# A Strassen-style decoder block in FP32R parts: whole keys and values in the store, two value products exchanged, xi panels in banks 2 and 3

### What is the reference?

```python
def mixer_block(x, ...):
    h = rmsnorm(x, g_mix)
    za, zb, zc, zg = jnp.split(h @ w_in, IN_SPLITS, axis=-1)
    ya = chunked_spatial_gating(gelu(za), a_ln_g, a_ln_b, a_ws, a_bs) @ w_branch_a   # layernorm of v, tril(W_s) v
    yb = short_gated_conv(zb, b_conv) @ w_branch_b     # gb, gc, xi = split(zb): gb * conv3(gc * xi)
    yc = multiscale_pool(zc, c_wg, c_scale) @ w_branch_c
    gates = sigmoid(zg.reshape(nb, s, 3, D) + b_gate)
    return x + (gates[:, :, 0] * ya + gates[:, :, 1] * yb + gates[:, :, 2] * yc) @ w_o

def cross_attention(x, mem, g_x, g_m, w_q, w_kv, w_o):
    q = (rmsnorm(x, g_x) @ w_q).reshape(nb, s, 4, 256)
    k, v = jnp.split(rmsnorm(mem, g_m) @ w_kv, 2, axis=-1)
    p = softmax(q . k / 16)                            # per head, 256 memory tokens
    return x + (p . v) @ w_o
# then swiglu_ffn and a final rmsnorm; x is 512 x 1024, mem 256 x 1024, all float32
```

### Which lines change?

The stored keys and values are kept in float32 as one tile each, stored by SyncE and not by ScalarE, and split into high and low parts after they have come back. The values tile lies at 120 KiB (the stored vh was at 112, vl at 120), the keys tile at 144. The product A22 is done ahead of S3. The sum b11 - b12 is formed ahead of the sums of weights. Both xi panels are accumulated in banks 2 and 3 (before: the first in 0 and 1, the second in 2 and 3). The places of the high and low parts in the lists of ScalarE and VectorE follow. For the prediction: gth is at 96 KiB and gtl at 112, four buffers of 4 KiB each.

```diff
-S3 = GC[1] + 1
-A22 = S3 + 1
-XI0 = A22 + 1
+A22 = GC[1] + 1
+S3 = A22 + 1
+XI0 = S3 + 1
...
-    kv_store = nc.dram_tensor("kv_store", (4, P, KT * M), F32).ap()
+    kv_store = nc.dram_tensor("kv_store", (2, P, KT * M), F32).ap()
...
-    kht = at("kht", 144, [KT, M], F32R)
-    klt = at("klt", 152, [KT, M], F32R)
+    keys = at("keys", 144, [KT, M])
+    values = at("values", 120, [MT, D])
+    keys_again = at("keys_again", 104, [KT, M])
...
-            sp.dma_start(a21[:], weights[S3 - 2]).then_inc(pair_here, 16)
-            sp.dma_start(a22[:], weights[A22 - 2]).then_inc(pair_here, 16)
+            sp.dma_start(a21[:], weights[A22 - 2]).then_inc(pair_here, 16)
+            sp.dma_start(a22[:], weights[S3 - 2]).then_inc(pair_here, 16)
+            sp.wait_ge(v_scaled, 4)
+            sp.dma_start(kv_store[1], values[:].rearrange("p a b -> p (a b)")).then_inc(values_stored, 16)
+            sp.wait_ge(k_scaled, 4)
+            sp.dma_start(kv_store[0], keys[:].rearrange("p a b -> p (a b)")).then_inc(keys_stored, 16)
...
-                    copy(vh[:, mt, half * S:(half + 1) * S], bank[b][:], scale=small(RM + mt)).then_inc(vh_ready, 1)
-
-            def k_hi(n):
-                act.wait_ge(k_scaled, n + 1)
-                copy(kht[:, 2 * n:2 * n + 2, :], bank[n][:].rearrange("p (t m) -> p t m", t=2)).then_inc(kh_ready, 1)
+                    copy(values[:, mt, half * S:(half + 1) * S], bank[b][:], scale=small(RM + mt)).then_inc(v_scaled, 1)
...
-            k_hi(0)
...
-            k_hi(1)
...
-            v_hi(1)
...
-            k_hi(2)
-            k_hi(3)
-            act.wait_ge(vh_ready, 4)
-            act.wait_ge(vl_ready, 4)
-            for i, part in ((2, vh), (3, vl)):
-                act.dma_start(kv_store[i], part[:].rearrange("p a b -> p (a b)").bitcast(F32)).then_inc(v_kept, 16)
+            t_hi(0, 0, 0, 1)
             v_gelu(0, 6)
             v_gelu(1, 7)
-            act.wait_ge(kh_ready, 4)
-            act.wait_ge(kl_ready, 4)
-            for i, part in ((0, kht), (1, klt)):
-                act.dma_start(kv_store[i], part[:].rearrange("p a b -> p (a b)").bitcast(F32)).then_inc(k_kept, 16)
-            act.wait_ge(sums_formed, 2)
+            act.wait_ge(sums_formed, 3)
             halves_hi(s1h, a21, (sums_hi, sums_hi))
-            t_hi(0, 0, 0, 3)
             act.wait_ge(ws_masked, 4)
             copy(wsh[:], wsr[:]).then_inc(wsh_ready, 1)
             split_hi_halves(GC[1])
-            act.wait_ge(k_kept, 32)
...
-            split_hi_halves(S3)
             t_hi(3, 3, 2, 8)
+            split_hi_halves(A22)
+            act.wait_ge(keys_stored, 16)
             for m in range(2):
                 hold(m, (value_part, 4), u_snap, 0)
-            split_hi_halves(A22)
+            split_hi_halves(S3)
             v_gelu(2, 2)
             v_gelu(3, 3)
+            v_square(2)
+            v_square(3)
+            split_hi(XI0)
+            v_normed_hi(2)
+            v_normed_hi(3)
             act.wait_ge(value_out, 4)
             for m in range(2):
                 hold(m, (panel_done, S3 + 1), u_snap, 0)
-            v_square(2)
-            v_square(3)
-            split_hi(XI0)
             u_gelu(2, 0)
             u_gelu(3, 1)
-            v_normed_hi(2)
-            v_normed_hi(3)
             u_gelu(0, 6)
             u_gelu(1, 7)
...
-            for i, part in enumerate((kh, kl, vh, vl)):
-                act.dma_start(part[:].rearrange("p a b -> p (a b)").bitcast(F32), kv_store[i]).then_inc(kv_back, 16)
+            act.dma_start(keys_again[:].rearrange("p a b -> p (a b)"), kv_store[0]).then_inc(kv_back, 16)
+            act.dma_start(values[:].rearrange("p a b -> p (a b)"), kv_store[1]).then_inc(kv_back, 16)
...
             split_hi(Q0 + 1)
+            act.wait_ge(kv_back, 32)
+            copy(kh[:], keys_again[:]).then_inc(kv_hi, 1)
+            copy(vh[:], values[:]).then_inc(kv_hi, 1)
             q_hi(0)
...
-            def v_lo(half):
-                for mt in range(MT):
-                    b = (6 if half == 0 else 4) + mt
-                    dve.wait_ge(vh_ready, 2 * half + mt + 1)
-                    cs = slice(half * S, (half + 1) * S)
-                    lo_scaled(vl[:, mt, cs], bank[b][:], small(RM + mt), vh[:, mt, cs]).then_inc(vl_ready, 1)
-
             def k_scale(n):
                 dve.wait_ge(panel_done, K0 + n + 1)
                 dve.wait_ge(spread_m_read, 1)
-                V.tensor_tensor(bank[n][:], bank[n][:], rstd_m[:], ALU.mult).then_inc(k_scaled, 1)
-
-            def k_lo(n):
-                dve.wait_ge(kh_ready, n + 1)
-                lo(klt[:, 2 * n:2 * n + 2, :], bank[n][:].rearrange("p (t m) -> p t m", t=2),
-                   kht[:, 2 * n:2 * n + 2, :]).then_inc(kl_ready, 1)
+                V.tensor_tensor(keys[:, 2 * n:2 * n + 2, :], bank[n][:].rearrange("p (t m) -> p t m", t=2),
+                                rstd_m[:].rearrange("p (t m) -> p t m", t=2), ALU.mult).then_inc(k_scaled, 1)
...
             k_scale(2)
-            v_lo(1)
+            k_scale(3)
+            b11, b12, b21, b22 = (quarter(q) for q in range(4))
+            dve.wait_ge(hl_ready, KT)
+            V.tensor_tensor(b11, b11, b12, ALU.subtract).then_inc(sums_formed, 1)
             split_lo_halves(GC[0])
...
-            k_lo(2)
-            k_scale(3)
...
+            t_lo(0, 0, 0)
+            dve.wait_ge(pair_here, 32)
+            V.tensor_tensor(a11[:], a11[:], a21[:], ALU.add).then_inc(sums_formed, 1)
             for m in range(2):
                 add_held(m, (panel_done, A12 + 1), 0, p1_snap, 6)
-            k_lo(3)
-            dve.wait_ge(pair_here, 32)
-            V.tensor_tensor(a11[:], a11[:], a21[:], ALU.add).then_inc(sums_formed, 1)
-            dve.wait_ge(sums_formed, 1)
+            dve.wait_ge(sums_formed, 2)
             V.tensor_tensor(a21[:], a21[:], a22[:], ALU.add).then_inc(sums_formed, 1)
-            dve.wait_ge(hl_ready, KT)
-            V.tensor_tensor(b11, b11, b12, ALU.subtract).then_inc(sums_formed, 1)
             centre(0)
-            dve.wait_ge(sums_formed, 2)
+            dve.wait_ge(sums_formed, 3)
             halves_lo(s1l, a21, s1h, sums_hi, 0, sums_lo)
-            dve.wait_ge(v_kept, 32)
-            t_lo(0, 0, 0)
             centre(1)
...
+            dve.wait_ge(values_stored, 16)
             t_lo(1, 2, 3)
...
-            split_lo_halves(S3)
             t_lo(3, 3, 2)
+            split_lo_halves(A22)
             for m in range(2):
                 add_held(m, (value_part, 4), 4, u_snap, 2)
-            split_lo_halves(A22)
+            split_lo_halves(S3)
             centre(2)
             centre(3)
-            dve.wait_ge(value_held, 8)
-            for m in range(2):
-                add_held(m, (panel_done, S3 + 1), 2, p5_snap, 0)
-            split_lo(XI0)
-            dve.wait_ge(value_out, 6)
-            V.memset(yp[:, :, 0:4], 0.0).then_inc(pad_ready, 1)
             variance(2)
             variance(3)
-            for m in range(2):
-                add_held(m, (panel_done, A22 + 1), 6, u_snap, 6)
+            split_lo(XI0)
             normed(2)
             normed(3)
             normed_lo(2)
             normed_lo(3)
+            dve.wait_ge(value_held, 8)
+            for m in range(2):
+                add_held(m, (panel_done, S3 + 1), 2, p5_snap, 0)
+            for m in range(2):
+                add_held(m, (panel_done, A22 + 1), 6, u_snap, 6)
+            dve.wait_ge(value_out, 6)
+            V.memset(yp[:, :, 0:4], 0.0).then_inc(pad_ready, 1)
             split_lo(XI0 + 1)
...
-                V.tensor_tensor(y[:, 4:4 + S], bank[2 * n + t][:], gcv[:, i, :], ALU.mult).then_inc(cx_ready, 1)
+                V.tensor_tensor(y[:, 4:4 + S], bank[2 + t][:], gcv[:, i, :], ALU.mult).then_inc(cx_ready, 1)
...
+            for part, whole, high, low in ((0, keys_again, kh, kl), (1, values, vh, vl)):
+                dve.wait_ge(kv_hi, part + 1)
+                lo(low[:], whole[:], high[:]).then_inc(kv_lo, 1)
...
-            pe.wait_ge(kl_ready, 2)
+            pe.wait_ge(k_scaled, 2)
             value_product(0, *of_panel(A11), plain(0, 0), start=True, done=panel_done)
-            pe.wait_ge(vl_ready, 2)
+            pe.wait_ge(v_scaled, 2)
             value_product(6, *of_panel(A12), plain(4, 0), start=True, done=panel_done)
-            fm_panel(GC[0], h_hi, h_lo, first_tile, [(vl_ready, 4)] * 2, first=4)
-            pe.wait_ge(kl_ready, 4)
+            fm_panel(GC[0], h_hi, h_lo, first_tile, [(v_scaled, 4)] * 2, first=4)
+            pe.wait_ge(k_scaled, 4)
             pe.wait_ge(gtl_ready, 1)
...
-            pe.wait_ge(value_held, 6)
-            pe.wait_ge(gtl_ready, 3)
-            value_product(0, *of_panel(S3), summed(1), done=panel_done)
             pe.wait_ge(gc_ready, 4)
             pe.wait_ge(gtl_ready, 4)
             value_product(6, *of_panel(A22), summed(3), start=True, done=panel_done)
-
```

(48 more changed lines are left out.)

### What does the profiler show before the change?

One profiled execution on the slowest core, in us unless ns is written; L12 is line 12 of the kernel. 1 busy time (PEld: TensorE's weight loads), 2 busy tenths in 40 slices (PEclk: granted clock), 3 DMA queues, 4 the chain that ended last, 5 costly groups with the idle time before them and its releaser, 6 DMA issues.

```text
span 882.7 us, 13646 instructions
## 1 busy us (share of the span) xinstructions
PE 866.6 (98%) x5348; PEld 782.2 (89%) x5348; DVE 674.8 (76%) x855; ACT 440.6 (50%) x673; POOL 92.6 (10%) x104
## 2 busy tenths in 40 slices
PE   9997989999999999999999999999999999999997
PEld 7995878999999999988888888899999999988885
DVE  6697869897776697765456465899888888789977
ACT  6763663465544444532234332555554455467555
POOL 0121111111121111014200045000000000000000
PEclk9998999999999999999999999999999999999999
DMA  9959869889988888382221113213222333367522
GB/s 344 399 199 356 241 105 246 246 267 258 253 241 232 242 227 213 131 346 96 96 96 48 49 54 137 96 48 134 105 95 95 100 118 102 99 247 239 191 95 96
DMA packets 29760, 154.09 MB, mean 175 GB/s; under 512 B 3137, under 2 KB 3265, under 8 KB 17473
## 3 DMA queue, kind: packets, MB, share of 16 engines
q1 hardware_dynamic: 19024, 106.57, 33.3%
q0 software_dynamic: 8944, 35.65, 18.6%
q10 hardware_dynamic: 1744, 11.22, 3.3%
HBM read 147.14 MB, written 40.37 MB: 212 GB/s over the span
## 4 chain that ended last, share of the span: by engine, by line
PE 92%; DVE 3%; ACT 2%; issue 2%; DMA 1%; POOL 0%; SPq 0%; POOLq 0%; DVEq 0%; ACTq 0%
PE psum L1935 30%; PE psum L1936 30%; PE psum L1937 30%; DMA pack<-first 1%; ACT blk L568 0%; PE psum L1969 0%; PE psum L2368 0%; PE psum L2241 0%; DVE blk L1202 0%; DVE psum L1877 0%; DVE fol L1202 0%; PE psum L1982 0%; PE psum L1985 0%; PE psum L1988 0%; ACT wh L568 0%
## 5 line engine op out<-in xcount | busy, mean ns | idle before, releaser
L1935 PE MATMUL psum<-th,w7h 128*128 128x256 f32 x504 | 143.0, 284 | 0.0
L1937 PE MATMUL psum<-th,w7l 128*128 128x256 f32 x504 | 142.9, 284 | 0.0
L1936 PE MATMUL psum<-tl,w7h 128*128 128x256 f32 x504 | 142.9, 283 | 0.0
L1202 DVE TENSOR_TENSOR wl<-raw,wh 128x2048 fp32r<-128x2048 f32 (+1 forms) x40 | 75.7, 1909 | 32.7 <-ACT wh L568 32.7
L1935 PEld LDWEIGHTS psum<-th,w7h 128*128 128x128 f32 x504 | 96.9, 192 | 0.1
L1936 PEld LDWEIGHTS psum<-tl,w7h 128*128 128x128 f32 x504 | 96.9, 192 | 0.0
L1937 PEld LDWEIGHTS psum<-th,w7l 128*128 128x128 f32 x504 | 96.9, 192 | 0.0
L1935 PE MATMUL psum<-gth,blk 128*128 128x256 f32 x256 | 72.7, 284 | 0.2 <-ACT gsnap L568 0.2
L1936 PE MATMUL psum<-gtl,blk 128*128 128x256 f32 x256 | 72.6, 284 | 0.0
L568 ACT ACTIVATE blk<-raw 128x1024 fp32r<-128x1024 f32 (+1 forms) x38 | 46.4, 1236 | 48.9 <-PE psum L1937 23.3
L568 ACT ACTIVATE snap<-psum 128x256 f32<-128x256 f32 x72 | 27.6, 383 | 83.3 <-PE psum L1937 76.9
(11 more groups left out here) (320 smaller groups left out, 2390.4 us busy)
## 6 DMA issues: line engine op xcount, KB each, us to landing
raw<-weights SPq DMA_DIRECT2D x60, 1024.0 KB, 4.9
fo_sums<-fo POOLq DMA_DIRECT2D x10, 1024.0 KB, 7.3
fo_sums<-fo POOLq DMA_DIRECT2D x10, 768.0 KB, 11.6
sums<-w_sums SPq DMA_DIRECT2D x5, 1024.0 KB, 8.2
fo_sums<-fo_sums POOLq DMA_DIRECT2D x10, 512.0 KB, 14.7
raw<-fo_sums SPq DMA_DIRECT2D x10, 512.0 KB, 4.9
more<-fo_sums SPq DMA_DIRECT2D x10, 512.0 KB, 5.1
raw<-weights SPq DMA_DIRECT2D x5, 768.0 KB, 7.9
```

The costliest lines, as they stand in the source:

```text
L1202: return V.tensor_tensor(dst, v, f32(hi), ALU.subtract)
L1935: nc.tensor.matmul(dst, lh, rh, start=start, stop=False, **kw)
L1936: nc.tensor.matmul(dst, lh, rl, start=False, stop=False, **kw)
L1937: return nc.tensor.matmul(dst, ll, rh, start=False, stop=stop, **kw)
```

### What were the times without the change?

| | before |
|---|---|
| time, median of 3 runs | 886.44 us (885.42 to 886.52) |
| profiled execution: time / span | 884.4 us / 882.7 us |
| TensorE busy | 866.6 us (98%) |
| VectorE busy | 674.8 us (76%) |
| ScalarE busy | 440.6 us (50%) |
| chain that ended last, share of TensorE | 92% |
| DMA | 154.09 MB, mean 175 GB/s |

### What did the forecast say?

TensorE, busy 98% of the span, was taken to bound the kernel. Terms of 5.9 + 1.4 + 2.3 = 9.6 us, less 0.3 us for new small waits, gave 877.1 us, range 875.6 to 880.6 us.

### Faster or slower?

The kernel now needs 1.3% less time.

The changed kernel takes 873.93 us (median of 4 runs, 873.69 to 874.0); the kernel before took 885.93 us beside it (4 runs, 884.71 to 886.52). The ratio is 0.9866, 95% interval 0.9849 to 0.9883: faster by 12.0 us (10.4 to 13.4). The profiled executions are 884.4 and 873.69 us, their spans 882.7 and 871.9 us: 10.7 us before rounding.

The account below looks back on a forecast made before the run.

Parts of the forecast that it names:

- 0.3 us held back: Allowance for new small waits of TensorE, taken off the predicted gain: 0.3 us.
- the stall: TensorE's gap before the first summed value product, behind the store of vl: 5.9 us idle, 1.4 us low clock.
- the two short waits: TensorE waits for u_snap (1.2 us) and the low part of the first xi panel (1.1 us): 2.3 us gained.
- The first step: Removing TensorE's gap before the first summed value product gives back 5.9 us idle and 1.4 us low clock.
- The second step: Hiding TensorE's waits for u_snap and the first xi panel under other matmuls gains 2.3 us.
- What was expected of the exchange: A22 between the short waits, xi panel in banks read early: both hide under 5.5 us of matmuls, gaining 2.3 us.
- The rival that was named: Stores on SyncE delay second gc panel some 10 us, TensorE waits: about 888.5 us; chance of slower 0.03.

### Why the time fell by 12.0 us, and where the prediction missed it

The kernel fell from 885.93 to 873.93 us. The prediction was 877.1 us with a range of 875.6 to 880.6 us: a gain of 9.6 us, less 0.3 us held back, from a median of 886.44 us. The direction was right and both mechanisms that it named (the stall behind the store, the two short waits) were there. What failed were the sizes of their terms and the number that they were taken from. The 3.2 us between 877.1 and 873.93 us are 0.5 us on the stall, 0.6 us on the short waits, 0.3 us held back for nothing, and 1.8 us because waits read in one execution were subtracted from the median of others.

**The main cause is a store that landed too late.** In the kernel before, ScalarE issued the stores of the high and low part of the values at 65.4 and 65.7 us. The low part of the first token sum goes into the buffer of the stored high part, and VectorE waits for both stores before it writes there; the second landed at 80.5 us, and VectorE stood 5.00 us for it. TensorE stood 6.1 us and then lost 1.6 us at 1.2 GHz (matmuls of 512 columns 0.427 us apart in place of 0.227). With the whole tiles alone, without the new product order and banks, the kernel took 877.12 us, 8.2 us below the kernel before. The runs split the mechanism:

- With the new order and banks and the four parts stored as before, the kernel took 881.74 us.
- With whole tiles stored at the old time by ScalarE and the old wait, it took 877.68 us; with each tile stored twice in that arrangement, 880.7 us. So a second megabyte ahead of the end of the wait costs about 3 us.
- With the store at 58 us in place of 64 us, issued by SyncE and ahead of the load of the second gc panel, and still the old wait, it took 874.07 us: the earlier issue, with its new queue and company, is worth 3.6 us.
- Without that wait, 873.93 us: with an early store, the wait and the low part's place behind it cost next to nothing.

With the wait kept, one store in place of two ahead of it (3.0 us) and an issue 6 us earlier (3.6 us) thus carry most of the gain of the whole tiles; about 1 us is left, for the work of VectorE and ScalarE that is gone and for stores that leave at 64.0 us and not at 65.4 us; neither was tested alone. The prediction had put the gain down to the buffer being free of the store and to the low part's earlier place in the list; neither is needed, since with the wait and the later place put back the kernel was as fast, within a microsecond. Whether a free buffer alone, beside a late store, would have done as well was not tried.

The record holds a cheaper candidate. The times from issue to landing of the two stores in the kernel before are:

```profile
kv_store<-vh ACTq DMA_DIRECT2D x1, 1024.0 KB, 12.4
kv_store<-vl ACTq DMA_DIRECT2D x1, 1024.0 KB, 14.8
```

The high part had thus landed at 77.8 us, 2.7 us before the low part, and only its buffer was about to be overwritten. A wait for that store alone would by these numbers have ended 2.7 us earlier, an estimate that no run tested.

**The first step, the stall, was mis-sized by 0.5 us.** The prediction gave 5.9 us for standing still and 1.4 us for the low clock, from busy time by stretches. The start-to-start distances give 6.14 and 1.62 us. A stretch cut at a round number leaves out the parts of the stall beside it, and a count of matmuls is whole.

**The second step, the two short waits, was mis-sized by 0.6 us.** The prediction took 1.2 and 1.1 us from the list of waits. From start to start they cost 1.48 and 1.44 us: the list gives the idle time behind the modelled end of the last matmul (its bar is 0.39 us, the next starts after 0.227 us), and the first matmul after a wait is another 0.1 us slow. With the order and banks alone the span fell by 2.5 us and the median by 3.5 us (1.9 to 4.5). What was expected of the exchange was right, and its condition too: with the products exchanged and the xi panels in the old banks the kernel took 882.44 us, because the first xi panel then stood 5.7 us for banks 0 and 1.

**The 0.3 us held back for new waits were not needed.** The copies back and the splits before the attention gave no wait of TensorE: its list after holds only four entries, two at the start and two far behind the change, and everything from 148.98 us of the kernel before to its end came 10.7 us earlier.

**The largest part of the miss is the number that the terms were taken from.** With both steps at their measured size and nothing held back the sum is 10.7 us (7.8 and 2.9), which is what the spans of the profiled executions differ by; the medians differ by 12.0 us, and from the 886.44 us of the prediction by 12.5 us. The profiled execution of the kernel before took 884.4 us; the one after took 873.69 us with a median of 873.93 us. The prediction took from a median what it had read in an execution 2.0 us below it, though both numbers stood in the table. Where ordinary executions of the kernel before lose that further time was not seen, and the cause stays open. The length of the low clock is a candidate: in the traces here it cost 1.4 to 3.0 us behind standstills of 2.7 to 6.2 us. In the kernel with whole tiles stored late and once, time and clock do go together: the executions with a mean granted clock of 0.997 took 878.2 and 878.4 us, those with 0.998 and 0.999 both took 877.1 us. In the kernel before they don't: its executions beside the experiments all have 0.995 or 0.996 and lie between 884.0 and 885.9 us. And the kernel with whole tiles and the old order has no long stall and scatters by 1.4 us too.

**The rival that was named, the second gc panel late behind the stores, did not come but was near.** After the change that panel landed at 76.7 us, 12.7 us after its issue, and ScalarE stood 3.4 us for it; its low part ended at 80.1 us and TensorE came at 81.08 us. In a profiled execution of the kernel with the wait put back the panel landed at 78.6 us and TensorE did wait 1.0 us there.

### What carries over to other kernels?

Where a buffer is reused behind a store, follow the landing and not the issue, and ask which stores the wait counts: issuing early (3.6 us, with another queue), and storing a value once and splitting it after it comes back (3.0 us), paid here with the wait left in place. A wait of TensorE is best priced from start to start, against the distance at full rate, including the matmuls at low clock that follow; and the profiled execution should be set beside the median before its waits are taken from the median. A product moved into a gap needs a bank pair that is free at its new place, and so does whatever follows the product that it displaced.

### What did the runs show of the hardware?

The time at the low clock did not follow the length of the standstill. Standing 5.1, 5.8, 6.1 and 6.2 us, TensorE afterwards lost 3.0, 1.4, 1.6 and 1.8 us, and even 2.7 us of standing was followed by 1.7 us of loss, while 1.2 to 1.4 us cost only the slow first matmul (0.1 to 0.2 us). What it followed is how long TensorE worked before the granted clock rose again: 6.1, 2.8, 3.3 and 3.6 us behind the restart in the four long cases, and about half of that is lost. Behind the 2.7 us standstill the clock was still 1.00 for the first 0.7 us of work (78.3 to 79.0 us) and 0.50 from 79.1 to 82.4 us, so it fell after the restart:

```profile
78.30:79.00 0.70, 0.70 (x3) 0.62 (x4) 0.70 (x2) 0.70 (x2) 0.58 (x1) 1.00 0.95 214
79.10:82.40 3.30, 3.30 (x9) 2.58 (x8) 3.27 (x4) 1.70 (x3) 0.34 (x1) 0.50 0.97 96
```

The five traces have 6, 7, 8, 9 and 14 starts more than 0.3 us behind the one before. The Trainium skill, in TensorE: Matmul & The Clock Gate, section "What's actually happening", says that the number of slow matmuls at the start of one and the same kernel differs from run to run. These are five different kernels, one execution each, so they can't show that; they show only that the count behind a stall in mid-kernel spreads as widely. At the low level, 1.2 GHz, matmuls of 512 columns start 0.427 us apart, at 2.4 GHz 0.227 us.

A 1 MB store was 9.0 us on its way when SyncE issued it at 58 us, 13.1 us when ScalarE issued it at 64 us, and 14.8 us as the second of two at 65.7 us. In these stretches the mean busy share of the DMA engines was 1.01, 0.94 and 0.98, at 374, 348 and 378 GB/s. The landing of the same store moved from 66.8 to 77.0 us when its issue moved from 57.8 to 63.9 us.
